# The opening units of four weight pairs in a SwiGLU stage: three gate products first, then their three up products, with the up block awaited at the fourth product

## What was changed

The semaphore that counted both products of a unit (`ff_ps`) becomes two, one for the gate products (`ff_ps0`) and one for the up products (`ff_ps1`); GpSimd, SyncE, ScalarE and VectorE wait for the same product as before. A product is now a function of its own, `half(k_, which)`, which waits only for its own weight block, and only in the pair's first unit. At the head of pairs 2, 3, 4 and 5 TensorE runs the gate products of the pair's first three units, then their three up products; from the fourth unit on the order is as before. ScalarE and VectorE keep their order of units.

```diff
@@ GpSimd, the loads of the pairs (SyncE's two waits change in the same way)
         for j in (2, 3):
-            e.wait_ge(*W("ff_ps", LAST_OF[j - 2], 1))
+            e.wait_ge(*W("ff_ps1", LAST_OF[j - 2]))
             pair(j)
...
@@ TensorE
             elif k_ == FIRST_COL4:
                 e.wait_ge(*W("xn2T", 16))
-            if n == 0 and k_ == FIRST_OF[j]:
-                for which in range(2):
-                    e.wait_ge(*W("w_slot%d" % (2 * (j % 2) + which), j))
-            for which in range(2):
-                w = slot_of(j, which)
-                bk = bank(("ff", k_, which), "gs" if which == 0 else "hid", k_)
-                for k in range(8):
-                    ins = e.matmul(bk[:, :cn], lhsT=w[:, k, 128 * n:128 * n + 128], rhs=xn2T[:, k, c0:c0 + cn], start=(k == 0), stop=(k == 7))
-                ins.then_inc(*N("ff_ps", k_, which))
-                B.drop(("ff", k_, which))
+            half(k_, 0)
+            half(k_, 1)
+
+        def half(k_, which):
+
+            j, col, n = UNITS[k_]
+            c0, cn = COLS[col]
+            w = slot_of(j, which)
+            if k_ == FIRST_OF[j]:
+                e.wait_ge(*W("w_slot%d" % (2 * (j % 2) + which), j))
+            bk = bank(("ff", k_, which), "gs" if which == 0 else "hid", k_)
+            for k in range(8):
+                ins = e.matmul(bk[:, :cn], lhsT=w[:, k, 128 * n:128 * n + 128], rhs=xn2T[:, k, c0:c0 + cn], start=(k == 0), stop=(k == 7))
+            ins.then_inc(*N("ff_ps%d" % which, k_))
+            B.drop(("ff", k_, which))
...
-        for k_ in range(7, NU):
+        for k_ in range(7, FIRST_OF[2]):
             samples(k_)
             unit(k_)
+        for j in (2, 3, 4, 5):
+            first = FIRST_OF[j]
+            for which in range(2):
+                for k_ in range(first, first + 3):
+                    half(k_, which)
+            for k_ in range(first + 3, LAST_OF[j] + 1):
+                unit(k_)
@@ ScalarE, Silu of the gate product
-            e.wait_ge(*W("ff_ps", k_, 0))
+            e.wait_ge(*W("ff_ps0", k_))
@@ VectorE, the product into hid
-            e.wait_ge(*W("ff_ps", k_, 1))
+            e.wait_ge(*W("ff_ps1", k_))
```

More of the change, by code:

```diff
@@ L371, in sync @@
         store_h(16)
-        e.wait_ge(*W("ff_ps", LAST_OF[3], 1))
+        e.wait_ge(*W("ff_ps1", LAST_OF[3]))
         e.dma_start(out=gfin[:], in_=nfin.partition_broadcast(128)).then_inc(*Dm("gfin"))
@@ L377, in load_hd @@
             if i < 4:
-                e.wait_ge(*W("ff_ps", NU - 1, 1))
+                e.wait_ge(*W("ff_ps1", NU - 1))
                 for s in (range(3) if i == 0 else ()):
@@ L523, in pool @@
         for j in (4, 5):
-            e.wait_ge(*W("ff_ps", LAST_OF[j - 2], 1))
+            e.wait_ge(*W("ff_ps1", LAST_OF[j - 2]))
             pair(j)
         e.dma_start(out=wpp[:], in_=ksrc(wpp_d, 0, D)).then_inc(*Dm("w_pp"))
-        e.wait_ge(*W("ff_ps", LAST_OF[4], 1))
+        e.wait_ge(*W("ff_ps1", LAST_OF[4]))
         for j in range(2):
```

## What the kernel has to compute

```python
h = h + concatenate([o_a, o_b]) @ w_out
xn2 = _rmsnorm(h, norm_ffn)
h = h + (silu(xn2 @ w_ffn_gate) * (xn2 @ w_ffn_up)) @ w_ffn_down      # 1024 -> 2816 -> 1024
gate = sigmoid(_rmsnorm(h, norm_ple) @ w_ple_gate)
h = h + gate * (p_l @ w_ple_proj)
y = _rmsnorm(h, norm_final)
```

## The kernel as it stood

| | us |
|---|---|
| Median of 3 runs | 1077.72 (1077.03 to 1077.82) |
| Profiled execution, its own time | 1078.24 |
| Span of its slowest core (core 4) | 1076.2 |
| Spans of cores 0 to 7 | 1066.5, 1074.9, 1075.3, 1070.2, 1076.2, 1070.6, 1074.3, 1067.1 |
| TensorE (PE) busy on core 4 | 991.1 (92%) |
| of it, the gate and up products, `L722` at 512 and 288 columns in slots 0 to 3 | 293.8, in 1600 matmuls |
| VectorE (DVE) / ScalarE (ACT) busy | 456.2 (42%) / 395.5 (37%) |
| Mean granted TensorE clock | 0.97 on each core, to two figures (0.970 to 0.975) |

### Its profile

One profiled execution on the slowest core, in us unless ns is written; L12 is line 12 of the kernel. 1 busy time (PEld: TensorE's weight loads), 2 busy tenths in 40 slices (PEclk: granted clock), 3 DMA queues, 4 the chain that ended last, 5 costly groups with the idle time before them and its releaser, 6 DMA issues.

```text
span 1076.2 us, 16765 instructions; the slowest of 8 cores (1066.5 to 1076.2 us)
## 1 busy us (share of the span) xinstructions
PE 991.1 (92%) x5531; PEld 502.3 (47%) x5531; DVE 456.2 (42%) x694; ACT 395.5 (37%) x679; POOL 202.1 (19%) x300
## 2 busy tenths in 40 slices
PE   3989898989878998889989899999999999999995
PEld 1445444534444454434435646455555444444442
DVE  2075337542844256546893112121221344444444
ACT  3464455544554454433214111111112333333333
POOL 5912310231004100312221200000000122111221
PEclk9999999999988998989999999999999999999998
DMA  9971024102310139518521796505052121222211
GB/s 179 165 129 41 1 103 119 55 1 98 102 46 2 35 119 198 152 38 171 144 84 50 104 171 98 79 1 79 1 79 84 44 79 62 71 82 84 84 53 49
DMA packets 59195, 89.73 MB, mean 83 GB/s; under 512 B 2843, under 2 KB 42331, under 8 KB 59097
## 3 DMA queue, kind: packets, MB, share of 16 engines
q0 software_dynamic: 28400, 29.40, 19.5%
q1 hardware_dynamic: 30713, 59.28, 17.3%
HBM read 92.96 MB, written 25.95 MB: 110 GB/s over the span
## 4 chain that ended last, share of the span: by engine, by line
PE 79%; DVE 8%; issue 5%; ACT 3%; DMA 3%; POOL 1%; DVEq 0%; ACTq 0%; POOLq 0%; SPq 0%
PE pg L722 26%; PE pg L906 15%; PE pg L586 11%; PE pg L617 6%; PE pg L931 5%; PE pg L701 5%; PE pg L584 3%; DVE L L1360 2%; DMA slot<-wu 2%; PE pg L939 1%; ACT xtok L958 1%; PE pt L571 1%; DVE ctmp L1536 1%; DVE V L1461 1%; PE pg L657 1%
## 5 line engine op out<-in xcount | busy, mean ns | idle before, releaser
L722 PE MATMUL pg<-xn2T,slot 128*128 128x512 bf16 (+1 forms) x1600 | 293.8, 345 | 5.3 <-DMA slot<-wu 5.2
L722 PEld LDWEIGHTS pg<-xn2T,slot 128*128 128x128 bf16 x1600 | 156.7, 99 | 138.2 <-issue 15.5
L906 PE MATMUL pg<-wdn,hid 128*128 128x512 bf16 (+1 forms) x748 | 166.5, 379 | 0.0
L1522 DVE TENSOR_TENSOR hid<-hid,pg 128x512 bf16<-128x512 bf16 (+1 forms) x110 | 65.2, 594 | 216.9 <-PE pg L722 214.1
L958 ACT ACTIVATE hid<-pg 128x512 bf16<-128x512 f32 (+1 forms) x110 | 57.4, 522 | 250.1 <-PE pg L722 250.0
L586 PE MATMUL pg<-xnT,win 128*128 128x512 bf16 x512 | 121.4, 396 | 4.3 <-DVE lnB L1421 2.8
L617 PE MATMUL pg<-u,diag 128*128 128x512 bf16 x496 | 114.7, 390 | 0.3 <-issue 0.3
L906 PEld LDWEIGHTS pg<-wdn,hid 128*128 128x128 bf16 (+1 forms) x748 | 73.0, 99 | 84.3 <-issue 0.4
L586 PEld LDWEIGHTS pg<-xnT,win 128*128 128x128 bf16 x512 | 51.3, 101 | 68.9 <-issue 14.7
L617 PEld LDWEIGHTS pg<-u,diag 128*128 128x128 bf16 x496 | 48.8, 100 | 60.9 <-issue 7.2
L931 PE MATMUL pg<-wpgs,xn3T 128*128 128x512 bf16 (+1 forms) x272 | 64.3, 379 | 3.0 <-DVE xn3T L1652 3.0
(11 more groups left out here) (210 smaller groups left out, 1102.7 us busy)
## 6 DMA issues: line engine op xcount, KB each, us to landing
hst<-xp SPq DMA_DIRECT2D x16, 512.0 KB, 8.0
h1s<-hst SPq DMA_DIRECT2D x16, 512.0 KB, 3.9
hd<-h1s SPq DMA_DIRECT2D x16, 512.0 KB, 4.2
yp<-yb SPq DMA_DIRECT2D x16, 512.0 KB, 2.9
xst<-xp SPq DMA_DIRECT2D x13, 512.0 KB, 4.6
win<-w_in POOLq DMA_DIRECT2D x6, 1024.0 KB, 19.0
slot<-wg POOLq DMA_DIRECT2D x5, 1024.0 KB, 14.3
slot<-wu POOLq DMA_DIRECT2D x5, 1024.0 KB, 21.5
```

Of the source, the lines that this page charges most:

```text
L722: ins = e.matmul(bk[:, :cn], lhsT=w[:, k, 128 * n:128 * n + 128], rhs=xn2T[:, k, c0:c0 + cn], start=(k == 0), stop=(k == 7))
L906: ins = e.matmul(bk[:r, :], lhsT=hid[:, k, tok(i)], rhs=wd[:, k, 512 * half:512 * half + 512], start=(k == 0), stop=(k == 21))
L1522: e.tensor_tensor(out=h_, in0=h_, in1=B.at(("ff", k_, 1))[:, :cn], op=ALU.mult).then_inc(*N("hid", k_))
```

## Measured

The edit saved 0.55% of the run time.

The changed kernel took 1071.59 us, the kernel before 1077.72 us; the ratio is 0.9945, 95% interval 0.9925 to 0.9964. The time of a kernel is the median of all its executions, while a ratio leaves out those in which the cores of a die ran at a lower granted clock and took longer (before 1096.08 us, after 1098.15 and 1214.26 us, and in the experiments 1184.27 us with both blocks awaited first and 1193.34 us with two gates ahead). In the profiled execution the cores' spans were 1068.3, 1069.2, 1065.6, 1067.5, 1066.6, 1066.0, 1068.5 and 1068.4 us. Before, six cores lay above 1070 us; now none does.

The account below looks back on a forecast made before the run. TensorE was taken to bound the kernel; on core 4, 5.2 us of stop plus 1.7 us of clock gave 6.9 us saved, span 1069.3, plus 1.5 us to measured time, about 1071; predicted 1071.2 us, between 1069.3 and 1074.3.

Parts of the forecast that it names:

- The gate block is there in time: Head of pair 2: gate block lands 12.4 us after issue, at about 609.5 us, ahead of the stop at 611.83.
- three gates are long enough: Stop before pair 2: 24 gate matmuls take about 5.1 us of 5.23, to 616.95 us, near the up block's landing.
- The clock comes back with the stop: Behind pair 2's stop: first 8 matmuls took 3.4 us at 1.2 GHz; without the stop 1.7 us more are saved.
- It reaches the end: Behind pair 2: all is TensorE's chain, no later load of a pair is awaited, so the 6.9 us reach the end.
- Two cores were reckoned: Whole-kernel span: core 4 comes out at 1069.3 us, core 1, which waited 4.0 us, at about 1069.2.
- the sum: Core 4, pair 2: 5.2 us of stop plus 1.7 us of clock, 6.9 us saved.
- Reordering pairs 3 to 5 costs nothing: Pairs 3 to 5: no gain, no cost, since Silu and product take 0.60 and 0.69 us against 1.7 per half unit.
- the danger that was named at about 1083 us: Four pair heads: TensorE waits 1.3 us for Silu and product, plus 1.7 us half clock; 12 us lost; slower 0.04.

## Looking back

### Why the prediction was right

The forecast was 1071.2 us, within 1069.3 to 1074.3; measured were 1071.59 us, against 1077.72 before, ratio 0.9945 (0.9925 to 0.9964).

**The cause.** On the slowest cores TensorE stood still for 4.0 to 5.2 us at the head of pair 2, waiting for the up block, and ran about 3.4 us at a granted clock of 0.50 (1.2 GHz) around and behind its restart, which cost 1.7 us more. Three gate products, which need only the gate block, take 5.2 us and fill the stop: in the trace after, no core waited there. With the new order but both blocks awaited first, the kernel took 1078.03 us, ratio to the kernel before 1.0002: order alone gives nothing. With the new order in pair 2 alone it took 1071.14 us: the stop there is what mattered. On one core that reached this place at the same moment in both traces, pair 2 shortened from 63.00 to 57.12 us, while pairs 3, 4 and 5 took 57.12, 57.28 and 28.3 us in both traces.

**The gate block is there in time, and three gates are long enough.** Right. It was reckoned to land at about 609.5 us on the slowest core, ahead of the stop at 611.8, and the up block about when the third gate product ends. In fact the gate block landed at 609.1 us there (issued at 596.70, 12.4 us to landing), 0.4 us sooner than reckoned, which changes nothing. On the slowest core after, the gate block landed at 608.9 us and the up block at 616.1 us, 0.7 us before the first up product. The size of the lead mattered: with one gate product ahead 2.5 us of stop were left and the kernel took 1075.69 us, with two ahead 0.9 us and 1073.98 us. The margin of three is thin: 0.7 us is less than half a gate product of 1.73 us.

**The clock comes back with the stop.** Right: 1.7 us were forecast. On the core followed through both traces the shares withheld before, 0.34 of 3.40 us and 0.17 of 3.20 us, make 1.7 us; after, the clock was 1.00, and the gate and up products went from 294.1 to 292.3 us busy. On the slowest core before they took 293.8 us, 1.5 us more than after. But a rule that I read from the trace of before, for kernels that keep part of the stop, did not hold: there, stops of 2.0 and 2.7 us lost no clock and those of 4.0 us and more did, and I took short stops to be free. With one gate product ahead of the up block, all four cores that stopped, for 2.1 to 2.8 us, lost it; the two of them with 2.1 and 2.5 us lost 1.8 and 1.9 us. With both blocks awaited first in the new order, a stop of 3.8 us lost none. So between 2 and 3.8 us the length of a stop does not say whether it costs clock; all seven stops of 4.0 us and more in the traces did. The Trainium skill, page "TensorE: Matmul & The Clock Gate", Part 1, says of the window over which the chip looks at activity that it is "free-running", so that the same kernel comes out differently by where its start falls. These stops would fit that, but no run here moved a stop on purpose. The stops of 2 to 3.8 us that lost clock are all from the kernel with one gate product ahead, and those that did not are all from kernels that wait for both blocks first, so it is not excluded that this difference between the kernels has a part in it.

**It reaches the end.** Right. Two cores were reckoned, at 1069.3 and 1069.2 us of span. The second came out at 1069.2 us, to the tenth, which is in part luck: in two other executions the same core had 1065.7 and 1067.3 us. The first ended at 1066.6 us, because in the profiled execution it was ahead before it came to this place (it issued the gate block of pair 2 at 593.87 us, against 596.70 before). Such differences come and go with each execution, and what the sum fits is the slowest core, whichever it is: 1069.2 us in the profiled execution, 1069.7 and 1069.1 us, on other cores, in the two others. For what lies between span and measured time 1.5 us were added, the median less the span; within the profiled execution itself it was 2.0 us before (1078.24 less 1076.2) and 2.0 after (1071.22 less 1069.2). With 2.0 us the sum would have been 1071.3 us.

**Reordering pairs 3 to 5 costs nothing.** Right, and it also brings nothing. The kernel with the new order in pair 2 alone took 1071.14 us, the whole change 1071.59 us. There was no wait of TensorE on a bank, the danger that was named at about 1083 us: six banks are taken in turn, and Silu (0.60 us) and product (0.69 us) are done well within the 1.73 us of each product.

### What to carry to other kernels

Where two loads are issued one behind the other and the engine stops for the second, wait for each where it is first used and put the work that needs only the first ahead; the number of products ahead is about the stop divided by the length of one, on the slowest core (here a stop of 5.2 us, by 1.73 us, makes three). A gate product gives its bank back once its Silu has read it, 0.60 us later, so three ahead made no wait for a bank; more than three were not tried. Take the stop from each core, not from one, and add what the clock shows behind it. Do it where the trace has a stop: in the pairs without one it changed nothing.

### What the runs showed of the hardware that was not expected

- Loss of clock did not follow the length of the stop. With the new order and both blocks awaited first, core 0 stopped for 3.79 us and ran on at 1.00. With the waits split and the old order, core 2 stopped for 2.07 us, began again at 613.14 us and ran at 0.69 on average over the next 3.4 us. The former by windows (PE, PEld, DVE, ACT and POOL busy, granted clock, DMA share, GB/s):

```profile
615.00:618.40 3.40, 3.35 (x16) 1.56 (x16) 0.00 (x0) 0.60 (x1) 0.00 (x0) 1.00 1.08 171
```

The latter by windows:

```profile
613.10:616.50 3.40, 3.36 (x11) 1.37 (x12) 0.69 (x1) 0.00 (x0) 0.00 (x0) 0.69 1.09 166
```

- The same pair of 1 MB loads on eight cores took quite different times to land: before, 8.2 to 12.7 us for the gate block and 14.7 to 19.2 us for the up block. In that trace the four cores that issued the gate block at 595.72 us or later had the slow landings (12.2 to 12.7 us), so the late cores also had the long stops; in the trace after, landings of 12.4 us came on cores that issued at 593.9 and 594.8 us too. What sets it was not tried.
